# Fourier inputs stored by the token's residue modulo 64, and three reorderings, in an encoder block on 8 cores

**Trace summary.** The page is one execution under the profiler, slowest core; times in us unless marked ns, Lnnn a source line. Parts: engine busy times, 40 slices in busy tenths (PEclk is TensorE's granted clock), DMA queues, the critical chain, the costliest instruction groups (busy, mean ns, idle before and its releaser), DMA issues. The chain is left out here.

```text
span 2446.5 us, 50981 instructions; the slowest of 8 cores (2432.5 to 2446.5 us)
## 1 busy us (share of the span) xinstructions
PE 2325.8 (95%) x20752; PEld 1624.7 (66%) x20752; DVE 1300.0 (53%) x1949; ACT 1575.3 (64%) x1945; POOL 334.9 (14%) x334
## 2 busy tenths in 40 slices
PE   5899949999999999999999699999999999999998
PEld 2444437777777777777776385867677685858584
DVE  4775313344444433355552285757667574848484
ACT  4554449999999999999999253535444353525252
POOL 2000000000000000000000031322222131313131
PEclk9999979999999999999999699999999999999999
DMA  9232143333333211322220442424243332415141
GB/s 166 89 105 85 34 54 47 43 44 47 47 44 44 44 32 40 70 62 62 53 46 35 155 164 78 157 94 147 95 138 104 133 126 104 156 52 181 61 162 46
DMA packets 143751, 210.94 MB, mean 86 GB/s; under 512 B 77296, under 2 KB 102512, under 8 KB 142064
## 3 DMA queue, kind: packets, MB, share of 16 engines
q1 hardware_dynamic: 92464, 184.08, 23.9%
q0 software_dynamic: 51056, 23.60, 8.1%
HBM read 199.78 MB, written 48.76 MB: 102 GB/s over the span
## 5 line engine op out<-in xcount | busy, mean ns | idle before, releaser
L700 ACT ACTIVATE Eb<-p 128x1024 bf16<-128x1024 f32 x1024 | 970.3, 1037 | 76.6 <-PE p L614 52.4
L638 PEld LDWEIGHTS p<-VA,Eb 128*128 128x128 bf16 x8192 | 546.5, 98 | 229.0 <-issue 10.3
L638 PE MATMUL p<-VA,Eb 128*128 128x129 bf16 x8192 | 641.5, 221 | 4.5 <-ACT Eb L700 0.3
L994 PE MATMUL p<-mixT,wup 128*128 128x257 bf16 x5632 | 624.8, 273 | 6.0 <-DMA wup<-wup_s 2.8
L994 PEld LDWEIGHTS p<-mixT,wup 128*128 128x128 bf16 x5632 | 544.8, 97 | 86.3 <-issue 8.0
L1030 ACT ACTIVATE tgv<-p,wcv 128x512 f32<-128x512 f32 x352 | 274.5, 780 | 243.7 <-PE p L994 243.7
L969 PE MATMUL p<-Wdn,aT 128*128 128x512 bf16 x1408 | 309.6, 379 | 0.0
L1087 DVE SCALAR_TENSOR_TENSOR tgv<-p,wcv,tgv 128x512 f32<-128x512 f32 x352 | 264.1, 750 | 85.0 <-ACT tgv L1030 85.0
L940 POOL TENSOR_TENSOR aT<-tgv 128x512 bf16<-128x512 f32 x176 | 224.0, 1273 | 415.3 <-DVE tgv L1088 415.3
L1088 DVE SCALAR_TENSOR_TENSOR tgv<-p,wcv,tgv 128x512 f32<-128x512 f32 x352 | 264.4, 751 | 12.5
L969 PEld LDWEIGHTS p<-Wdn,aT 128*128 128x128 bf16 x1408 | 136.6, 98 | 159.6
(11 more groups left out here) (173 smaller groups left out, 1998.7 us busy)
## 6 DMA issues: line engine op xcount, KB each, us to landing
wup<-wup_s SPq DMA_DIRECT2D x176, 512.0 KB, 3.6
xt<-x SPq DMA_DIRECT2D x32, 512.0 KB, 4.0
wup_s<-w_up POOLq DMA_DIRECT2D x16, 704.0 KB, 8.5
xA<-x SPq DMA_DIRECT2D x20, 512.0 KB, 4.5
y<-xA SPq DMA_DIRECT2D x20, 512.0 KB, 2.6
QB<-q_s SPq DMA_DIRECT2D x128, 64.0 KB, 2.2
y_s<-Yb SPq DMA_DIRECT2D x64, 128.0 KB, 1.7
xA<-y_s SPq DMA_DIRECT2D x16, 512.0 KB, 6.5
```

The source lines that it names most:

```text
L638: ins = e.matmul(bank(n, g)[:, k * 129:(k + 1) * 129], lhsT=Eb[:, si % NE, c, j * 128:(j + 1) * 128], rhs=VA[:, kt, h, :], start=(kt == 0 ...
L700: ins = e.activation(out=Eb[:, si % NE, :, :].rearrange("p c n -> p (c n)"), in_=ps[:, 0:1024], func=AF.Exp, scale=0.125)
L994: ins = e.matmul(pp[:, 255 + half * 257:512 + half * 257], lhsT=wup[n % NW][:, gv, kc, :], rhs=mixT[:, kc, col:col + 257], start=(kc == 0) ...
```

**Old kernel.**

| What | us |
|---|---|
| Median of three runs (2449.92 to 2462.09) | 2453.76 |
| The profiled execution, its time | 2447.99 |
| Its span on the slowest core (core 5) | 2446.5 |
| Spans of the eight cores | 2432.5 to 2446.5 |
| PE busy on core 5 (95% of the span) | 2325.8 |
| ACT busy (64%) | 1575.3 |
| DVE busy (53%) | 1300.0 |
| POOL busy (14%) | 334.9 |
| First stage on core 5, to the first instruction of attention | 293 |
| Attention, to the end of its last block | 293 to 1352 |
| Feed-forward stage | 1352 to 2446 |

**Reference program.**

```python
h = rmsnorm(x, g_mix);  z = h @ w_in                     # q, k, v: 4 heads; u: 512 channels
s = (q_c . k_c) * scale - slope_h * |pos_q - pos_k|      # c = 0, 1: two score maps a head
a = softmax(s_0) - lam * softmax(s_1);  o_da = rmsnorm(a @ v, g_subln) * 0.8
f = fft2(u by groups of 128 channels, axes=(position, channel), norm="ortho").real
o_ft = f @ w_ft                                          # one 128 x 128 map a group
x = x + concat(o_da, o_ft) @ w_out
up = conv3(rmsnorm(x, g_ffn) @ w_up) + b_conv            # 5632 channels, taps at s-1, s, s+1
x = x + (silu(gate) * val) @ w_down                      # gate, val: halves of up
return rmsnorm(x, g_final)
```

**Modification.** Four parts.

1. Storage of u. The eviction of u (L488) writes column 64 a + b of the sequence, a = 0 ... 63, to place 64 b + a, so that the 64 tokens of one residue are adjacent: each eviction writes, for each b, eight adjacent values, and reads PSUM with a step of 64 columns. The z step's weights are now 64 adjacent columns.
2. Order in attention. The two loads of the sine table come first on SP. In block 0 the steps stand at kt 13 (z 0), 17 (y 0), 22 (z 1), 26 (y 1) in place of three z and three y; every later block has the steps one pair later, and block 21 has two pairs in place of one. The lambda products on VectorE come after the third step's eviction, not the fourth's, and ScalarE's exponential for lambda after 30 score tiles, not 26.
3. Feed-forward start, TensorE: each turn comes one output product later, and `jobs` with it.
4. Feed-forward start, VectorE: a tile's mean comes ahead of the next tile's residual add.

The diff:

```diff
--- before.py
+++ after.py
@@ -485,7 +485,7 @@
                                             e.tensor_copy(out=KH[oi - 4][0:64, 0, cols], in_=src[0:64, :])
                                             e.tensor_copy(out=KH[oi - 4][64:128, 1, cols], in_=src[64:128, :]).then_inc(s_evD, 1)
                                         else:
-                                            e.tensor_copy(out=mix[:, 4 + oi % 4, cols], in_=src).then_inc(s_evD, 1)
+                                            e.tensor_copy(out=mix[:, 4 + oi % 4, :].rearrange("p (b a) -> p b a", a=64)[:, :, (sp - 1) * 8:sp * 8], in_=src.rearrange("p (a b) -> p b a", b=64)).then_inc(s_evD, 1)
                     values(NT - 1)
 
                 with nc.Block(no_gpsimd_drain=True) as block:
@@ -530,9 +530,11 @@
 
 
                 def uses_of(n):
-                    if n < 22:
-                        u = [(s0, "z", 3 * n + i) for i, s0 in enumerate((5, 13, 22)) if 3 * n + i < 64]
-                        u += [(s0, "y", 3 * n + i) for i, s0 in enumerate((9, 16, 26)) if 3 * n + i < 64]
+                    if n == 0:
+                        u = [(13, "z", 0), (17, "y", 0), (22, "z", 1), (26, "y", 1)]
+                    elif n < 22:
+                        u = [(s0, "z", 3 * n - 1 + i) for i, s0 in enumerate((5, 13, 22)) if 3 * n - 1 + i < 64]
+                        u += [(s0, "y", 3 * n - 1 + i) for i, s0 in enumerate((9, 16, 26)) if 3 * n - 1 + i < 64]
                     elif n < 30:
                         u = [(s0, "t", 4 * (n - 22) + i) for i, s0 in enumerate((5, 10, 15, 23))]
                     else:
@@ -547,12 +549,12 @@
                     return {"z": s_zev, "y": s_yev, "t": s_fev, "turn": s_mix}[kind], i + 1
 
                 def b_sync(e):
+                    for a in range(2):
+                        e.dma_start(out=mix[:, 2 + a, :], in_=mb_s[:, a * 4096:(a + 1) * 4096]).then_inc(s_mbl, 16)
                     for i, ld in enumerate((lq1_d, lk1_d, lq2_d, lk2_d)):
                         e.dma_start(out=lamt[:, i, :], in_=ld.partition_broadcast(128)).then_inc(s_lamt, 16)
                     e.dma_start(out=wcv[:, 0:3, :], in_=wconv_d.rearrange("t (c p) -> p t c", p=128), allow_slow_non_contiguous=True).then_inc(s_wcv, 16)
                     e.dma_start(out=wcv[:, 3, :], in_=bconv_d.rearrange("(c p) -> p c", p=128), allow_slow_non_contiguous=True).then_inc(s_wcv, 16)
-                    for a in range(2):
-                        e.dma_start(out=mix[:, 2 + a, :], in_=mb_s[:, a * 4096:(a + 1) * 4096]).then_inc(s_mbl, 16)
                     y2src = y_s.rearrange("b (r k) c -> r b k c", r=2)
 
                     def load_y2(q):
@@ -644,7 +646,7 @@
                         ps = bank(n, 3)
                         for g in range(4):
                             for ri in range(2):
-                                ins = e.matmul(ps[ri * 64:(ri + 1) * 64, g * 128:(g + 1) * 128], lhsT=mix[:, 4 + g, b:S_LEN:64], rhs=G[:, g, ri * 128:(ri + 1) * 128], start=(g == 0), stop=(g == 3))
+                                ins = e.matmul(ps[ri * 64:(ri + 1) * 64, g * 128:(g + 1) * 128], lhsT=mix[:, 4 + g, b * 64:(b + 1) * 64], rhs=G[:, g, ri * 128:(ri + 1) * 128], start=(g == 0), stop=(g == 3))
                         ins.then_inc(s_z, 1)
 
                     def step_y(n, b):
@@ -693,7 +695,7 @@
                 def b_scalar(e):
                     for si, (n, h, r, kt) in enumerate(steps):
                         ps = pa if si % 2 == 0 else pb
-                        if si == 26:
+                        if si == 30:
                             e.activation(out=lams[:, 2:4], in_=lams[:, 0:2], func=AF.Exp)._wait_ge(s_lam, 4).then_inc(s_lame, 1)
                         if si >= NE:
                             e.wait_ge(s_av, si - NE + 1)
@@ -781,7 +783,7 @@
                             normalize(n - 1)
                         for i, (_, kind, u) in enumerate(rest):
                             evict(n, kind, u)
-                            if n == 0 and i == 3:
+                            if n == 0 and i == 2:
                                 lambda_products()
                         for g in range(3):
                             w_ = 387 if g < 2 else 258
@@ -835,8 +837,9 @@
             jobs = []
             for k in range(5):
                 jobs.append(("out", k))
-                if k >= 1:
-                    jobs.append(("turn", k - 1))
+                if k >= 2:
+                    jobs.append(("turn", k - 2))
+            jobs.append(("turn", 3))
             jobs.append(("turn", 4))
             for b in range(NB):
                 for i in range(NCH):
@@ -975,8 +978,9 @@
                 e.wait_ge(s_wo, 16)
                 for k in range(5):
                     out_proj(k)
-                    if k >= 1:
-                        turn(k - 1)
+                    if k >= 2:
+                        turn(k - 2)
+                turn(3)
                 turn(4)
                 e.wait_ge(s_edge, 2)
                 for b in range(NB):
@@ -1092,9 +1096,9 @@
                 residual(0)
                 e.wait_ge(s_gf, 16)
                 for k in range(5):
+                    variance(k)
                     if k < 4:
                         residual(k + 1)
-                    variance(k)
                     normed(k)
                 e.wait_ge(s_wcv, 32)
                 for b in range(NB):
```

**Effect.** The kernel now needs 2.8% less time.

The changed kernel is faster: its runs stand to those of the kernel before as 0.9722 (95% interval 0.9679 to 0.9764), 2.8% less time where 2.4% was forecast. Its undisturbed executions took 2385.2, 2385.9 and 2389.6 us. The profiled execution took 2389.61 us, with core 3 the slowest.

A forecast was written before the change was run, and what follows sets the result against it. Bound by the longer of cores 5 and 7, with attention the longest stage. Core 7: 2445.6 - 25.3 - 13.4 - 19.4 + 1 = 2388.5; with 1.5 and 5.8 us carried over, 2396 us, range 2378 to 2416.

The forecast's parts named there:

- The table first: Start of attention: loading the sine table earlier removes TensorE's wait, gaining 31.5 us on core 5, 25.3 on core 7.
- nothing else takes the slot: Start of attention: no other wait replaces the removed sine table wait, so its whole gain is kept.
- late next: Blocks 0 and 1: b_conv, y stores and block 2's queries land later, y 3's eviction waits; counted as 0 us.
- the cover: Block 0: 4 us of margin between the sine table's arrival and the first y product, moved to kt 17.
- The z steps: Attention: adjacent weights cut each z step from 0.66 to 0.45 us, 13.4 us over 64 steps.
- The rival "unchanged": Attention: the z step stays at 0.66 us, limited by its 64 weight columns; 2409 us in all, chance 0.18.
- The storage of u: First stage: the strided eviction takes 1.2 us instead of 0.689, costing 1 us at the stage's end.
- My price of the rival: First stage: strided evictions cost 2.5 to 4.24 us, the tail grows 4 to 11 us; 2399 to 2432, chance 0.05.
- The five tiles: First output product to first up product: later turns fill TensorE's waits, gaining 19.5 us on core 5, 19.4 on core 7.
- the low-clock rival: Feed-forward start: TensorE's clock stays low in the five tiles; 2404 us in all, chance 0.08.
- The sum: Whole kernel: core 5 at 2383.1 us, core 7 the longer at 2388.5; 2396 as the median of the runs.
- core 7 would gain less than core 5: Start of attention: core 7's shorter table wait leaves it longest, so 5 us of core 5's gain go unseen.

The follow-up runs named there:

- the order alone: Kernel before with only attention's order changed (table loads first, block 0's steps later, lambda's instructions); attention 1028.9 us in the mean of cores, against 1055.0.
- the cast a block later: Changed kernel with each POOL cast of w_up moved behind its block's root, the first running in block 1; attention 1005.4 to 1008.2 us on all eight cores.

**Why the prediction came out as it did.**

- **The table first.** Right as to the wait: it is gone on every core, and the order alone takes 26.1 us off the mean. The step that missed is "nothing else takes the slot": a wait of 0 to 7.7 us, by the packets' times for instructions, came in, 6.9 us on core 7 and 7.7 on core 3, which became the slowest. What I had listed as late next did not come: no engine waits for a y store or a lambda load in blocks 0 and 1. The later places of the steps, which I counted as part of the cover, did nothing (1028.9 us of attention with them, 1028.7 without).
- **The z steps.** The mechanism was right, the term mis-sized: 13.4 us forecast, 18.6 measured. From its own first matmul to the next product the old step was right (0.66 against a median of 0.65), the new one wrong: 0.45 forecast, 0.35 measured. A z step's first matmul starts 0.09 us late, before the change and after it, so what it shows from its own start is 0.09 less than it costs (0.74 and 0.44). The value products behind the 0.45 start on time and show their whole cost. So a whole cost was taken from one that was 0.09 short. The trace of before held it: the value products ahead of a z step last 0.55 us to its start there (438.86 to 439.41 above), not the 0.45 of the earlier trace rows. The rival "unchanged" fell: 0.44 / 8 = 55 ns a pair with 64 weights. Here the trace differs from the 81 ns that the Trainium skill gives for sustained pairs with 128 moving columns ("TensorE: Matmul & The Clock Gate", Back-to-back issue gap).
- **The storage of u.** Forecast 1.2 us an eviction and 1 us in all; measured 0.688, and nothing for the stage beyond the spread of executions (291.5 against 291.4 in the mean). The read with a step costs nothing on VectorE here. The Trainium skill's rule on adjacent PSUM values ("Advanced Engine Details and Errata", Memory Cachelines) does not show in this engine's read: 0.688 us with the step, 0.689 without. My price of the rival was too low: 4 us for an eviction at 2.47; at 2.57 it is 15, as dear evictions in a row also hold TensorE's banks inside the stage, for 9.5 us.
- **The five tiles.** 19.5 us forecast for core 5 and 19.4 for core 7, 20.5 measured on both, with the clock at the higher level between the turns as assumed (1.00 on core 3, above); the low-clock rival fell.
- **The sum.** For the slowest core 2388.5 was forecast and 2388.1 measured. That these agree is luck. The z term was 5 us too small, the tiles 1, a cost of 1 for the storage did not come, and the new wait of up to 7.7 us was left out. It was also another core: core 7 was to be the slowest and took 2382.7, while core 3, which no term was worked out for, had the longest new wait and a main loop 4.9 us longer than in the execution before. That core 7 would gain less than core 5, for its shorter wait, did not hold either: core 7 lost 62.9 us, 3.9 of them in its main loop, and core 5 61.6, with a main loop 6.3 longer. In device times the miss shows: 2396 was forecast, with 5.8 us carried over from the median of before, and the median of the undisturbed executions is 2385.9.

**What to carry to other kernels.**

Read the cost of a step inserted on TensorE from the start of the step ahead of it to the start of the one behind, and read the old step and the stand-in for the new one in the same way: here every z step's first matmul starts 0.09 us late, and a stand-in that starts on time made the gain nearly a third too small. When a load is moved to the front, look at what shares its first microseconds: here the cast and TensorE's instructions came later once the table stood ahead of them, and the wait that was removed came back in part. In this kernel the change of layout was cheapest with a strided read of PSUM and short adjacent writes; the same move with scattered writes cost nearly four times as much.

**What the runs showed of the hardware.**

- VectorE reads PSUM with a step of 256 bytes and writes runs of eight adjacent 16-bit values at the contiguous rate (0.688 against 0.689 us for 128 x 512); with a read in order and single values written 128 bytes apart it takes 2.47 to 2.57 us. Turning the walk round took the t eviction from 2.466 to 0.692 us.
- A weight load of 64 columns 128 bytes apart shows 216 ns in the trace, and eight of them with their matmuls cost 0.74 us; with adjacent columns it shows 109 ns, and the eight cost 0.44.
- TensorE can stand still, with no releaser in the trace, until a packet of 16 KB of the DMA kind "instruction" has come. The runs above have 49 such waits of over 0.5 us, all at the start of attention and up to 8 us long, and in each TensorE went on 1.1 to 1.7 us after such a packet's end. With the table's loads and a casting DMA together the first packet of attention ended up to 26 us after the first exponential, and TensorE waited on most cores. With the cast a block later, the table's and the convolution's loads alone left at most 1.1 us.
